# Neighbouring weight units of a mixture of experts fetched as one transfer of 2 MB, with the order of the rows permuted

## The diff under test

From unit 32 of the stream to the last unit of the 31st expert, an even unit and its neighbour are loaded with one transfer of 2 MB, 128 partitions by 16 KB contiguous in DRAM, issued when both slots are free. `slot_in` of the even slot tells the landing of both; the odd unit's matmuls wait for it too. For this the rows are permuted: a partition holds two neighbouring rows of `w_gate_up` (before: the partition's row of each of two units), and four of `w_down` (before: two). The other units take their 8 KB out of the same 16 KB. The gather of tokens, the quarters of the gate/up columns and the reads of PSUM by VectorE take the order that goes with it. The number of matmuls, their sizes and the bytes moved stay.

```diff
--- before.py
+++ after.py
@@ -239,16 +239,16 @@
 
         def quarter(v, q, half):
 
-            pairs = v.rearrange("p s (m r) -> p s m r", r=2 * P)
-            return pairs[:, :, 2 * half:2 * half + 2, 2 * SLOTS * q:2 * SLOTS * (q + 1)]
+            fours = v.rearrange("p s (m r) -> p s m r", r=4 * P)
+            return fours[:, :, half, P * q:P * (q + 1)]
 
         def in_order(v):
 
-            return v.rearrange("p (m i c) -> p m c i", m=2, c=2)
+            return v.rearrange("p (i c) -> p c i", c=4)
 
         def chunked_half(v):
 
-            return v.rearrange("p (m c i) -> p m c i", m=2, c=2)
+            return v.rearrange("p (c i) -> p c i", c=4)
 
         def bc(v, n, at):
 
@@ -308,15 +308,28 @@
             link.n = n
             return link
 
-        def unit_src(e, u):
+        def unit_src(e, u, units=1):
 
             if u < NGU:
-                return w_gate_up[0, bass.ds(e, 1), u * P:(u + 1) * P, :].rearrange("a p c -> (a p) c")
-            r = 2 * P * (u - NGU)
-            return w_down[0, bass.ds(e, 1), r:r + 2 * P, :].rearrange("a (p c) n -> (a p) (c n)", c=2)
-
-        def unit_dst(slot, u):
-            return ring[:, slot * UNIT:(slot + 1) * UNIT]
+                r = 2 * P * (u // 2)
+                rows = w_gate_up[0, bass.ds(e, 1), r:r + 2 * P, :].rearrange("a (p c) n -> (a p) (c n)", c=2)
+            else:
+                r = 4 * P * ((u - NGU) // 2)
+                rows = w_down[0, bass.ds(e, 1), r:r + 4 * P, :].rearrange("a (p c) n -> (a p) (c n)", c=4)
+            return rows[:, u % 2 * UNIT:(u % 2 + units) * UNIT]
+
+        def unit_dst(slot, units=1):
+            return ring[:, slot * UNIT:(slot + units) * UNIT]
+
+        def doubled(n):
+
+            return RING + NU <= n < NU * (E - 1) and n % 2 == 0
+
+        def arrival(n):
+
+            lead = n - 1 if n % 2 and doubled(n - 1) else n
+            loads = [k for k in range(lead % RING, lead + 1, RING) if not (k % 2 and doubled(k - 1))]
+            return slot_in[lead % RING], 16 * len(loads)
 
         def slot_of(j, u):
 
@@ -376,8 +389,8 @@
             sp.dma_start(poolw[:, :, :], pool_w[0].rearrange("g c d -> c g d")).then_inc(pool_router_in, 16)
             sp.dma_start(wrt[:, :, :], w_router[0].rearrange("(k p) e -> p k e", p=P)).then_inc(pool_router_in, 16)
 
-            def load_unit(e, u, slot):
-                sp.dma_start(unit_dst(slot, u), unit_src(e, u)).then_inc(slot_in[slot], 16)
+            def load_unit(e, u, slot, units=1):
+                sp.dma_start(unit_dst(slot, units), unit_src(e, u, units)).then_inc(slot_in[slot], 16)
 
             load_unit(0, 0, 0)
             sp.wait_ge(proj_ps, 2)
@@ -448,13 +461,14 @@
                              for ne in (1, 2) if e + ne < E}
                 for u in range(NU):
                     n = NU * e + u + RING
-                    if n >= NU * E:
+                    if n >= NU * E or n % 2 and doubled(n - 1):
                         continue
 
-                    sp.wait_ge(w_used, used + (u + 1))
+                    units = 2 if doubled(n) else 1
+                    sp.wait_ge(w_used, used + (u + units))
                     if e == 0 and u >= NGU:
                         sp.wait_ge(side_ps, 2 + u + 1 - NGU)
-                    load_unit(following[n // NU - e], n % NU, n % RING)
+                    load_unit(following[n // NU - e], n % NU, n % RING, units)
 
             for e in range(E - 1):
                 refill(e)
@@ -1883,8 +1897,8 @@
                 for b in range(blocks):
                     for n in range(3):
                         for q in range(Q):
-                            rows = h2p[n][:, b, :].rearrange("p (j r) -> p j r", r=P)[:, :, SLOTS * q:SLOTS * (q + 1)]
-                            last = mm(ps[SLOTS * q:SLOTS * (q + 1), 2, 0:QD].rearrange("p (j i) -> p j i", i=SLOTS),
+                            rows = h2p[n][:, b, :].rearrange("p (m r c) -> p m c r", r=P, c=2)[:, :, :, SLOTS * q:SLOTS * (q + 1)]
+                            last = mm(ps[SLOTS * q:SLOTS * (q + 1), 2, 0:QD].rearrange("p (m c i) -> p m c i", c=2, i=SLOTS),
                                       hot[:, b, 0, :], rows, start=b == 0 and n == 0, stop=b == blocks - 1 and n == 2)
                 last.then_inc(gat_ps, 1)
 
@@ -1898,8 +1912,8 @@
                 last.then_inc(idx_ps, 1)
 
             def landed(e, u):
-                slot, turn = slot_of(e, u)
-                pe.wait_ge(slot_in[slot], (turn + 1) * 16)
+                slot, _ = slot_of(e, u)
+                pe.wait_ge(*arrival(NU * e + u))
                 return ring[:, slot * UNIT:(slot + 1) * UNIT].rearrange("p (s c) -> p s c", s=2)
 
             def gate_up_bias(g, banks, start=True):
@@ -1911,7 +1925,7 @@
                 for half in range(2):
                     for q in range(Q):
                         last = mm(ps[SLOTS * q:SLOTS * (q + 1), banks[half], 0:2 * P].rearrange(
-                            "p (s m r) -> p s m r", s=2, m=2), selu[:, :], quarter(bias, q, half), start=start, stop=False)
+                            "p (s r) -> p s r", s=2), selu[:, :], quarter(bias, q, half), start=start, stop=False)
                 last.then_inc(gub_used, 1)
 
             def gate_up_unit(e, u, half, banks, x, skip, opens):
@@ -1919,7 +1933,7 @@
                 w = landed(e, u)
                 for q in range(Q):
                     last = mm(ps[SLOTS * q:SLOTS * (q + 1), banks[half], 0:2 * P].rearrange(
-                        "p (s m r) -> p s m r", s=2, m=2), x[:, SLOTS * u:SLOTS * (u + 1)],
+                        "p (s r) -> p s r", s=2), x[:, SLOTS * u:SLOTS * (u + 1)],
                         quarter(w, q, half), start=opens and u == 0, stop=u == NGU - 1)
                 if half:
                     last.then_inc(w_used, 1 + (skip if u == NGU - 1 else 0))
```

## What the kernel has to compute

```python
D_MODEL = D_EXPERT = 1024; SEQ = 512; N_EXPERTS = 32; TOP_K = 4
# _moe(h, ...)
logits = (xt @ w_router + b_router).astype(jnp.float32)
top_val, top_idx = lax.top_k(logits, TOP_K)
gates = jax.nn.softmax(top_val, axis=-1)
...
def expert_block(args):
    e, tok, wt = args
    xb = xt[tok]
    gu = xb @ w_gate_up[e] + b_gate_up[e]
    gate = jnp.minimum(gu[:, :D_EXPERT], SWIGLU_LIMIT)
    up = jnp.clip(gu[:, D_EXPERT:], -SWIGLU_LIMIT, SWIGLU_LIMIT)
    act = (up + 1.0) * gate * jax.nn.sigmoid(SWIGLU_ALPHA * gate)
    yb = act @ w_down[e] + b_down[e]
    return yb * wt.astype(yb.dtype)[:, None]
```

## Where the time went without the edit

| | |
|---|---|
| time, median of 3 runs | 1306.69 us |
| profiled execution, its own time | 1305.55 us |
| its span | 1303.8 us |
| mean granted TensorE clock | 0.992 |
| TensorE matmuls busy | 1261.1 us, 97% |
| weight loads of TensorE busy | 748.1 us, 57% |
| VectorE busy | 519.7 us, 40% |
| ScalarE busy | 189.9 us, 15% |
| GpSimd busy | 162.8 us, 12% |
| moved by DMA | 455.71 MB, mean 350 GB/s |
| queue of the weights (q1) | 76400 packets, 445.69 MB |

### Profiler output for the unedited kernel

How to read it: one execution, slowest core, us unless ns; L and a number is a source line. 1 busy time by engine, 2 the same in 40 slices (tenths; PEclk the granted TensorE clock), 3 DMA queues, 4 the chain that set the end, 5 groups by cost and what they waited for, 6 DMA issues and landing times.

```text
span 1303.8 us, 52322 instructions
## 1 busy us (share of the span) xinstructions
PE 1261.1 (97%) x21821; PEld 748.1 (57%) x21821; DVE 519.7 (40%) x1733; ACT 189.9 (15%) x437; POOL 162.8 (12%) x267
## 2 busy tenths in 40 slices
PE   7999999999999999999999999999999999988885
PEld 4446654545666566565665665666666656654552
DVE  6454223447334333343343343343433433422237
ACT  3431123332100001000000000000000000000002
POOL 4100330122101101101011011011011010100111
PEclk9999999999999999999999999999999999999998
DMA  6453131619999999999999999999999999999997
GB/s 225 147 194 131 34 130 49 258 65 341 410 421 411 422 412 421 407 421 416 421 415 421 415 422 414 422 416 420 415 415 422 415 421 415 421 420 421 422 424 288
DMA packets 80501, 455.71 MB, mean 350 GB/s; under 512 B 11057, under 2 KB 23018, under 8 KB 30730
## 3 DMA queue, kind: packets, MB, share of 16 engines
q1 hardware_dynamic: 76400, 445.69, 83.9%
q0 software_dynamic: 3888, 8.40, 1.7%
q10 hardware_dynamic: 106, 0.04, 0.0%
HBM read 432.53 MB, written 23.27 MB: 350 GB/s over the span
## 4 chain that ended last, share of the span: by engine, by line
PE 82%; DMA 14%; DVE 2%; issue 1%; ACT 0%; DVEq 0%; SPq 0%; POOL 0%; POOLq 0%; ACTq 0%
PE ps L1921 34%; PE ps L1973 17%; DMA ring<-in_w_down_dram 12%; PE ps L1489 11%; PE ps L1887 6%; PE ps L1509 4%; PE ps L1550 2%; DMA x_rows_dram<-cat,rowi 1%; PE ps L1913 1%; PE ps L1964 1%; PE ps L1896 1%; PE ps L1543 1%; PE ps L1953 1%; DMA ring<-in_x_dram 0%; DMA ring<-x_rows_dram 0%
## 5 line engine op out<-in xcount | busy, mean ns | idle before, releaser
L1921 PE MATMUL ps<-ring,cat 128*32 128x256 f32 x9856 | 554.2, 381 | 9.9 <-DMA ring<-in_w_gate_up_dram 9.8
L1921 PEld LDWEIGHTS ps<-ring,cat 128*32 128x32 f32 x9856 | 307.8, 110 | 224.9 <-DMA ring<-in_w_gate_up_dram 13.7
L1973 PE MATMUL ps<-ring,cat 128*32 128x256 f32 x4800 | 274.6, 379 | 7.7 <-DMA ring<-in_w_down_dram 7.7
L1973 PEld LDWEIGHTS ps<-ring,cat 128*32 128x32 f32 x4800 | 142.4, 110 | 111.6 <-DMA ring<-in_w_down_dram 11.3
L1489 PE MATMUL ps<-hbuf,ring 128*128 128x512 f32 x320 | 146.0, 601 | 1.7 <-DVE hbuf L919 1.7
L1310 DVE TENSOR_REDUCE wslot<-ps 128x2 f32<-128x6 f32 x75 | 12.3, 164 | 311.8 <-ACT cat L845 310.3
L603 POOL DMA_INDIRECT pair_rows_dram<-cat,rowi x73 | 72.9, 998 | 433.8 <-ACT cat L845 433.8
L837 ACT ACTIVATE cat<-cat 128x128 f32<-128x128 f32 x154 | 47.6, 309 | 523.3 <-DVE cat L1334 523.3
L1887 PE MATMUL ps<-hbuf,cat 128*32 128x256 bf16 x2432 | 104.9, 273 | 0.6 <-DVE cat L1407 0.6
L1334 DVE TENSOR_SCALAR cat<-ps 128x128 f32<-128x128 f32 x154 | 44.8, 291 | 135.4 <-PE ps L1921 135.3
L1489 PEld LDWEIGHTS ps<-hbuf,ring 128*128 128x128 f32 x320 | 58.3, 190 | 67.2 <-issue 65.6
(11 more groups left out here) (369 smaller groups left out, 816.3 us busy)
## 6 DMA issues: line engine op xcount, KB each, us to landing
ring<-in_w_gate_up_dram SPq DMA_DIRECT2D x256, 1024.0 KB, 21.8
ring<-in_w_down_dram SPq DMA_DIRECT2D x128, 1024.0 KB, 11.0
ring<-in_w_in_dram SPq DMA_DIRECT2D x10, 1024.0 KB, 6.2
pair_rows_dram<-cat SPq DMA_DIRECT2D x4, 2048.0 KB, 10.8
ring<-pair_rows_dram SPq DMA_DIRECT2D x4, 2048.0 KB, 20.8
ring<-in_w_out_dram SPq DMA_DIRECT2D x1, 4096.0 KB, 13.0
ring<-in_x_dram SPq DMA_DIRECT2D x4, 512.0 KB, 5.5
x_rows_dram<-ring SPq DMA_DIRECT2D x2, 1024.0 KB, 9.9
```

The costliest lines, as they stand in the source:

```text
L1921: last = mm(ps[SLOTS * q:SLOTS * (q + 1), banks[half], 0:2 * P].rearrange("p (s m r) -> p s m r", s=2, m=2), x[:, SLOTS * u:SLOTS * (u + 1 ...
L1973: last = mm(ps[SLOTS * q:SLOTS * (q + 1), 1, 0:QD], actT[:, c // 4, SLOTS * (c % 4):SLOTS * (c % 4 + 1)], w[:, i, q * QD:(q + 1) * QD], st ...
```

## On the chip

About level: a run takes 0.38% more time than it did.

| | before | after |
|---|---|---|
| median, 9 runs each | 1306.06 us (1302.59 to 1307.56) | 1310.52 us (1308.95 to 1313.05) |
| ratio, 95% interval | | 1.0038 [1.0025, 1.0050] |
| span of the profiled execution | 1303.8 us | 1308.3 us |
| TensorE matmuls busy | 1261.1 us | 1266.7 us |
| packets of the weights' queue | 76400 | 51920 |

The kernel is slower by 4.5 us, where 1300 us had been predicted: just outside the range, and on the other side of the time before.

What follows compares the result with a forecast made beforehand. The prediction took the stream of weights to set the end, with TensorE's own work at most some 17.5 us above it. Its sum was 1306.7 - 8.5 (rate) + 2 (late requests) = 1300 us, 8 times in 10 between 1288 and 1310.

Steps and rivals of the forecast that it cites:

- a lead of loaded units: Until about 1150 us TensorE works off units already loaded, barely waiting; from then the stream of weights sets the end.
- TensorE's 17.5 us of waits for weights: TensorE's waits for weights, 9.8 and 7.7 us, taken as the room for a gain of 8.5 us.
- The gain in rate: Between 400 and 1265 us, halved packets and completions give back 1% of 865 us, so 8.5 us less.
- The late request: Where the queue runs dry, a pair asked for later adds up to 0.86 us per dip, 2 us in all.
- The late landing: A unit's landing is told up to 2.5 us later; counted at nothing, as the last expert is loaded singly.
- A smaller loss: Rival in the weights' stream: the dips grow with no gain in rate, ending near 1311 us; no chance of its own.
- The gather at a stride of two elements: Rival: gather matmuls half as fast, 1.31 us more in some 75 blocks, 98 us, about 1387 us; chance 7%.

## Review

### Why the prediction was wrong

The kernel became slower, 1310.52 against 1306.06 us, because a pair of weight units is asked for and told as one. Put on the kernel before by themselves, with transfers of 1 MB as they were, telling a unit's landing only with its neighbour's cost 8.1 us (1313.6 against 1305.5 us) and asking for a unit only when its neighbour's slot is free as well cost 5.3 us (1310.8 us). Both together, as pairs of 2 MB with runs of 8 KB, cost 11.1 us (1316.4 against 1305.3 us). The runs of 16 KB gave 6.6 us back: pairs with them took 1309.8 us, the gather reading neighbouring elements as before. The 4.5 us that are left of the 11.1 are the loss.

**What bounds the kernel.** The prediction had TensorE work off a lead of loaded units until 1150 us, and then the stream of weights set the end. TensorE did set the pace of the kernel before until about 1123 us, but not by a lead that ran out. Experts of three and of two blocks take turns there, in a cycle of five blocks. Transfers run short in an expert of three blocks, since slots come free only in its last block, and TensorE meets the latest weights afterwards. Five blocks of 12.31 us are 61.5 us, and the cycle took 61.72 us; two experts' 24 units at 2.5 us each are 60 us. Of ten such cycles (617.20 us) TensorE was held up for only 1.8 us, but there was next to nothing to spare: with the pairs the weights set the pace, and ten cycles took 622.6 us whether a block of TensorE took 12.37 or 12.31 us. What ends at about 1123 us are the experts of three blocks; after them an expert has 24.6 us of matmuls and some 30 us of transfers, and 16.2 of TensorE's 17.5 us of waits for weights lie there. The sign was there in the rows: the later request was counted at the dips of the rate, and the dips came back every 62 us or so all through the stage.

**The gain in rate, counted where it could not be had.** It was put at 1% and at 8.5 us, counted over the 865 us from 400 to 1265 us. The full stream rose from 419 to 423 GB/s to 425 to 430, some 1.5%. But for most of these 865 us TensorE set the pace of the kernel before, and a faster stream had only its 1.8 us of waits to win in ten cycles; from the last 145 us, 1.5% would be some 2 us (an estimate). So as a gain on the kernel before, 8.5 us counted on room that was not there. The 6.6 us were measured between two kernels with pairs, of 8 KB and of 16 KB runs, in both of which the weights set the pace; that they come near 8.5 us is luck. The 16 KB run without a pair was not measured. The reason given was half right: with half the completions and packets of 8 KB the rate did not move (419 to 423 GB/s), so the longer packets alone gave it. The Trainium skill, page "DMA: Bandwidth & Descriptors", section "Why small descriptors are slow (HBM only)", names a fixed overhead for each packet. The trace agrees that a packet saved is time saved: a packet of 16 KB takes 611 ns where two of 8 KB take 2 times 311, 11 ns less (medians of the packet records, 500 to 1100 us).

**The late request, put too low.** It was reckoned at up to 0.86 us in each dip, 2 us in all. The delay of one request was right: before, the first request of the next w_down came 3.03 us after the block's gate/up matmuls began (973.87 - 970.84 us), after, 3.84 us (978.43 - 974.59). But there are twelve such cycles or so, each lost some 0.35 us, and alone it cost 5.3 us, by its interval between 3.5 and 8.0.

**The late landing, put at nothing: the step that weighed most.** The prediction named it ("told up to 2.5 us later") and let it go at nothing, because the last expert is loaded singly. It cost 8.1 us: not at the end but mostly in the cycles (6.5 us in ten of them), where TensorE begins the second-last unit of an expert only when the last is there too, and has 1.93 us of matmuls left where it had 1.07. In the prediction's sum the measured terms are 11.1 for both delays together, less 6.6, so 4.5 us more. That is no check from outside, as both terms are differences to one run, the pairs of 8 KB runs; the two delays measured one by one are: 5.3 and 8.1 us, 13.4 in sum, which agrees with 11.1 only within their intervals.

**The rivals.** A smaller loss, "the dips growing with no gain in rate", was said to end near 1311 us, and 1310.5 were measured. That is half luck: the dips grew, from some 410 to 390 GB/s, but the rate outside them rose by 1.5%, and with no gain in rate the pairs took 1316.4 us. The gather at a stride of two elements was given 7% to be half as fast (98 us). It is 5% slower (1.37 us of a block where it was 1.31), which cost 2.2 us on single transfers (1308.1 against 1305.9 us). On pairs nothing of it shows within the intervals, 1.0038 [1.0025, 1.0050] with it and 1.0029 [1.0017, 1.0041] without, and ten cycles took 622.57 and 622.61 us: TensorE waits less where it works longer. The Trainium skill, page "SBUF — State Buffer", section "Door 1: The DMA port swizzle (why `[64,N]` ≈ `[32,N]`)", has strides of up to eight bf16 elements for free; here a stride of two, in a pattern with one dimension more, cost 0.06 us on 1.31, and the measurement decides.

**What stays open.** Runs of 16 KB without the late request or the late landing were not tried, nor smaller mixes (pairs only in experts of two blocks). How the 0.86 us of each delay turns into 0.35 us a cycle for the request and 0.65 us for the landing is not resolved in single waits.

### What to carry to other kernels

When an engine and the transfers are both near 100% busy, look for a period in the dips of the rate, measure the cycle, and find out which of the two sets its pace and how much the other has to spare. Price a change by what it does to requests and landings in each cycle, not by the rate in full stream; a faster stream gains nothing where the engine sets the pace. Joining two transfers joins two requests and two landings as well: each delays a hand-over by one unit's work, and that must be paid for out of the longer packets. Here a price of 11.1 us stood against a gain of 6.6.

### What the runs showed of the hardware

- Loading from DRAM with runs of 16 KB in place of 8 KB raised the full stream from 419 to 423 GB/s to 425 to 430. Transfers of 2 MB with runs of 8 KB stayed at 419 to 423: the transfer's size alone gave nothing.
- A DMA share of 1.01 over 600 us did not mean an unbroken stream: inside it, for 2 us, the share was 0.94 and the rate 352 GB/s in place of 417. After the change the share over the same 600 us was 0.99, and 0.69 in the 2 us of a dip, at 180 GB/s.
- 48 bf16 matmuls of TensorE with a moving operand at a stride of two elements took 1.37 us, with neighbouring elements 1.31 us.
- Reading 8 KB out of every 16 KB of DRAM, each half with a transfer of its own, took no longer than whole runs of 8 KB one behind the other (1305.9 against 1305.3 us, ratio 1.0005 [0.9996, 1.0014]), also from 1150 to 1250 us, where the transfers set the pace: 421 GB/s in both.
